# Four edits to a hybrid attention and RWKV-7 layer: key norms on column tiles, v centred early, wd's lower products between its pairs, key rotation as two items

### What does this kernel compute?

```python
u = rms_norm(h, norm_gain[layer])
p = jnp.einsum('btd,dc->btc', u, w_in[layer])
q, k = rotary(...), rotary(...)                     # attention: causal softmax over 256 tokens
y_a = moba_attention(q, k, v) * jax.nn.silu(gate_a)
# RWKV-7: r, k, v, w, a from token-shifted columns of p
kk = kk * lax.rsqrt(jnp.maximum(jnp.sum(kk * kk, axis=-1, keepdims=True), 1e-24))
state = state * w_t + sa[..., None] * (kk_t * a_t) + v_t[..., None] * k_t     # one step per token
y = einsum(state, r_t)
mu = jnp.mean(y, axis=-1, keepdims=True)            # over the 64 channels of a head
var = jnp.mean(jnp.square(y - mu), axis=-1, keepdims=True)
y = (y - mu) * lax.rsqrt(var + GN_EPS) * gn_gain + gn_bias + bonus * v
y_b = y * jax.nn.silu(gate_b)
h = h + concatenate([y_a, y_b]) @ w_out;  out = rms_norm(h, final_gain)
```

### What does the change do?

- The products for wd's lower part (formerly eight after the last pair) stand behind the upper ones of each pair; k's early pieces are used behind pairs 2 and 3 instead of 0 and 1. VectorE also makes the lower part of piece 2.
- The squares become the moving side of four products of 256 columns; head_ind, now 32 columns wide, is the stationary side, and pair p writes partitions 32p to 32p + 31 of one bank. ScalarE copies the sums, two transposes (nT) bring them to tokens. Item ("kn", 0) goes, one item "kn" stands after r 1, "nT" after r 2, and A 1 moves from after r 3 to behind A 0.
- vT's copy goes from ScalarE to VectorE: a sum over each head's 64 channels and v minus a 64th of it.
- center and its constant are gone. ScalarE squares a chunk's output from the bank and copies chunks 0 to 2. One item "yg" on VectorE multiplies the chunks by the gate. var 0 and rstd 0 move ahead of wo 0, spread 0 ahead of wo 1, var 1 ahead of wo 2.
- Rotation is an item per tile; the key's first tile goes ahead of U2 0 and R 0.

```diff
-for _name, _n in (("ident", P), ("head_mean", PAIRS * HEADS), ("center", P), ("head_sum", P), ("gram_mask", P), ("head_ind", 2),
+for _name, _n in (("ident", P), ("head_mean", PAIRS * HEADS), ("head_sum", P), ("gram_mask", P), ("head_ind", 32),
...
-    ("w", "wd", 0), ("on", "dve", "lo", 1), ("take", "wd"),
+    ("w", "wd", 0), ("on", "dve", "lo", 1), ("on", "dve", "lo", 2), ("take", "wd"),
...
-    ("w", "r", 1), ("kn", 0),
-    ("w", "r", 2), ("kn", 1), ("A", 0),
-    ("w", "r", 3), ("A", 1), ("take", "r"), ("rk",), ("rkp",),
+    ("w", "r", 1), ("kn",),
+    ("w", "r", 2), ("nT",), ("A", 0), ("A", 1),
+    ("w", "r", 3), ("take", "r"), ("rk",), ("rkp",),
...
-    ("w", "aq", 3), ("take", "aq"), ("scatter", 3),
+    ("w", "aq", 3), ("rot", "aq", 0), ("rot", "aq", 1), ("scatter", 3),
...
-    ("w", "ak", 3), ("T1", 1), ("U1", 1), ("Y2", 0),
-    ("w", "av", 0), ("U2", 0), ("R", 0), ("take", "ak"),
+    ("w", "ak", 3), ("T1", 1), ("U1", 1), ("rot", "ak", 0), ("Y2", 0),
+    ("w", "av", 0), ("U2", 0), ("R", 0), ("rot", "ak", 1),
...
-    ("w", "gb", 3), ("R", 3), ("take", "gb"), ("PT", 6), ("PT", 7), ("SA", 3), ("mid", 0),
-    ("w", "wo", 0), ("on", "act", "hi", 38), ("PV", 3), ("Yc", 3), ("var", 0), ("rstd", 0),
-    ("w", "wo", 1), ("spread", 0), ("on", "dve", "gn", 0, 0), ("on", "dve", "gn", 0, 1), ("mid", 1), ("on", "act", "hi", 39),
-    ("w", "wo", 2), ("on", "act", "gn", 0, 0), ("on", "act", "gn", 0, 1), ("var", 1), ("on", "act", "hi", 40), ("rstd", 1),
+    ("w", "gb", 3), ("R", 3), ("take", "gb"), ("PT", 6), ("PT", 7), ("SA", 3), ("var", 0), ("rstd", 0),
+    ("w", "wo", 0), ("on", "act", "hi", 38), ("PV", 3), ("Yc", 3), ("yg",), ("spread", 0),
+    ("w", "wo", 1), ("on", "dve", "gn", 0, 0), ("on", "dve", "gn", 0, 1), ("on", "act", "hi", 39), ("var", 1),
+    ("w", "wo", 2), ("on", "act", "gn", 0, 0), ("on", "act", "gn", 0, 1), ("rstd", 1), ("on", "act", "hi", 40),
...
+                elif kind == "kn":
+                    act.wait_ge(thw1_done, 2)
+                    act.wait_ge(cs_done, 2)
+                    copy_out(item, sums, lambda b: b[:, 0:SEQ])
...
-                elif kind == "vT":
-                    if a[0] >= 2:
-                        taken(act, "Yc", a[0] - 2)
-                        taken(act, "St", a[0] - 2)
-                    copy_out(item, sav[C:P, a[0] % 2, :, :], lambda b: b[C:P, :].rearrange("p (h v) -> p h v", h=HEADS))
...
-                    copy_out(item, yc[:, :, a[0] * C:(a[0] + 1) * C], pairs_v)
-                elif kind == "mid":
-                    bank = full_bank(act, item)
-                    A(gn_r[:, a[0], :, :], tiles_v(bank), ACT.Square).then_inc(csq_done, 1)
+                    c = a[0]
+                    y = pairs_v(full_bank(act, item))
+                    A(gn_r[:, c // 2, :, c % 2 * C:(c % 2 + 1) * C], y, ACT.Square).then_inc(csq_done, 1)
+                    if c < CHUNKS - 1:
+                        empty(A(yc[:, :, c * C:(c + 1) * C], y, ACT.Copy), item)
...
-                elif item == ("kn", 1):
-
-                    bank = full_bank(dve, ("kn",))
+                elif kind == "nT":
+
+                    bank = full_bank(dve, item)
                     for cc in range(2):
                         for par in range(2):
-                            src = bank[64 * cc:64 * cc + 64, 0:2 * TT * PAIRS].rearrange("p (t a s) -> p t a s", a=PAIRS, s=2)
+                            src = bank[64 * cc:64 * cc + 64, 0:TT * P].rearrange("p (t a s) -> p t a s", a=PAIRS, s=32)
                             dst = nrm[64 * par:64 * par + 64, :].rearrange("p (t b a) -> p t b a", t=TT, b=2)
                             ins = V.tensor_scalar(dst[:, :, cc, :], src[:, :, :, par], 1e-24, -1.0, ALU.max, ALU.mult)
-                    empty(ins, ("kn",))
-                    taken(dve, "kn")
+                    empty(ins, item)
+                    taken(dve, "nT")
...
-                elif item in (("take", "aq"), ("take", "ak")):
+                elif kind == "rot":
                     dve.wait_ge(rk_prod, 1)
-                    for t in range(TT):
-                        rotate(a[0], t, rot if a[0] == "aq" else rot_k, t + (0 if a[0] == "aq" else TT))
+                    name, t = a
+                    rotate(name, t, rot if name == "aq" else rot_k, t + (0 if name == "aq" else TT))
...
+                elif kind == "vT":
+                    c = a[0]
+                    v = full_bank(dve, item)[C:P, :].rearrange("p (h v) -> p h v", h=HEADS)
+                    V.tensor_reduce(v_sum[C:P, c, :], v, AX.X, ALU.add).then_inc(v_summed, 1)
+                    dve.wait_ge(v_summed, c + 1)
+                    if c >= 2:
+                        taken(dve, "Yc", c - 2)
+                        taken(dve, "St", c - 2)
+                    sums = v_sum[C:P, c, :].unsqueeze(2).to_broadcast([C, HEADS, HEAD])
+                    empty(V.scalar_tensor_tensor(sav[C:P, c % 2, :, :], sums, -1.0 / HEAD, v, ALU.mult, ALU.add), item)
...
-                elif kind == "mid":
-                    t = a[0]
-                    bank = full_bank(dve, item)
+                elif kind == "yg":
+
+                    last = CHUNKS - 1
+                    for c in range(last):
+                        taken(dve, "Yc", c)
                     dve.wait_ge(gb_done, PAIRS)
-                    dve.wait_ge(csq_done, t + 1)
-                    if t:
-                        dve.wait_ge(gn_step, 2)
-                    empty(V.tensor_tensor(yz[:, :, :], tiles_v(bank), g_b[:, :, t * P:(t + 1) * P], ALU.mult), item)
+                    early = yc[:, :, 0:last * C]
+                    V.tensor_tensor(early, early, g_b[:, :, 0:last * C], ALU.mult).then_inc(yc_gated, 1)
+                    dve.wait_ge(csq_done, CHUNKS)
+                    empty(V.tensor_tensor(yc[:, :, last * C:SEQ], pairs_v(full_bank(dve, ("Yc", last))), g_b[:, :, last * C:SEQ],
+                                          ALU.mult), ("Yc", last))
                 elif kind == "rstd":
...
-                    taken(dve, "mid", t)
+                    if t == 0:
+                        dve.wait_ge(yc_gated, 1)
+                    else:
+                        taken(dve, "Yc", CHUNKS - 1)
                     y = full_bank(dve, ("spread", t, j))[:, 0:SEQ].rearrange("p (a v) -> p a v", a=2)
-                    V.tensor_tensor(y, y, yz[:, pairs, :], ALU.mult).then_inc(gn_step, 1)
+                    V.tensor_tensor(y, y, yc[:, pairs, tok], ALU.mult).then_inc(gn_step, 1)
...
-                    for k in range(KC):
-                        pe.wait_ge(u_hi_done, k // 2 + 1)
-                        mm(bank[:, 0:SEQ], h8[:, k, :], u_hi[:, k, :], start=(k == 0), stop=False)
-                        if k in (1, 3):
-                            early = k // 2 + 1
+                    for pair in range(KC // 2):
+                        pe.wait_ge(u_hi_done, pair + 1)
+                        for k in (2 * pair, 2 * pair + 1):
+                            mm(bank[:, 0:SEQ], h8[:, k, :], u_hi[:, k, :], start=(k == 0), stop=False)
+                        if pair == 0:
+                            lo_ready(pe, n)
+                        for k in (2 * pair, 2 * pair + 1):
+                            mm(bank[:, 0:SEQ], l8[:, k, :], u_hi[:, k, :], start=False, stop=False)
+                        if pair >= 2:
+                            early = pair - 1
                             hi_ready(pe, early)
                             for j in range(2):
                                 for i in range(2):
                                     for m in range(2):
                                         ch = (2 * j + m) * P
                                         mm(banks[PLACE[("k", j)][0]][:, m * SEQ:(m + 1) * SEQ], w_hi[early][:, i, ch:ch + P],
-                                           u_hi[:, k - 1 + i, :], start=(k == 1 and i == 0 and m == 0), stop=False,
+                                           u_hi[:, 2 * (early - 1) + i, :], start=(early == 1 and i == 0 and m == 0), stop=False,
                                            skip_group_check=True)
-                    lo_ready(pe, n)
-                    for k in range(KC):
-                        mm(bank[:, 0:SEQ], l8[:, k, :], u_hi[:, k, :], start=False, stop=False)
...
-            def norms(half):
+            def norms():
 
                 bank = free_bank(pe, ("kn",))
-                for p in range(2 * half, 2 * half + 2):
-                    pe.wait_ge(kk_sq, p + 1)
-                    for t in range(TT):
-                        at = 2 * (t * PAIRS + p)
-                        ins = mm(bank[:, at:at + 2], rn[:, p, t * P:(t + 1) * P], cn("head_ind"), start=True, stop=True)
-                if half == 1:
-                    fill(ins, ("kn",))
+                pe.wait_ge(kk_sq, PAIRS)
+                for p in range(PAIRS):
+                    ins = mm(bank[32 * p:32 * p + 32, 0:SEQ], cn("head_ind"), rn[:, p, :], start=True, stop=True)
+                fill(ins, ("kn",))
+
```

(19 more changed lines are left out.)

### What does the profiler show before the change?

The page is one execution under the profiler, slowest core; times in us unless marked ns, Lnnn a source line. Parts: engine busy times, 40 slices in busy tenths (PEclk is TensorE's granted clock), DMA queues, the critical chain, the costliest instruction groups (busy, mean ns, idle before and its releaser), DMA issues.

```text
span 191.3 us, 4860 instructions
## 1 busy us (share of the span) xinstructions
PE 179.6 (94%) x1982; PEld 156.2 (82%) x1982; DVE 117.9 (62%) x284; ACT 96.8 (51%) x184; POOL 91.6 (48%) x54
## 2 busy tenths in 40 slices
PE   7979999999999999999899899999999989999980
PEld 6779999999999987888777678886997967778870
DVE  0898568938727998660225759448146795456672
ACT  4793799754246630436322365652551946261342
POOL 4088538999959440089649007140314228144000
PEclk9999999999999999999999999999999999999998
DMA  6997843657497428795743401603033030800022
GB/s 224 320 347 242 316 141 114 200 189 218 82 232 287 142 64 186 187 287 179 248 146 113 159 5 19 204 9 105 2 115 98 15 110 3 329 0 5 0 110 110
DMA packets 14648, 28.03 MB, mean 147 GB/s; under 512 B 7546, under 2 KB 7930, under 8 KB 14626
## 3 DMA queue, kind: packets, MB, share of 16 engines
q1 hardware_dynamic: 14482, 27.52, 45.9%
q10 hardware_dynamic: 144, 0.20, 0.3%
HBM read 25.88 MB, written 1.84 MB: 145 GB/s over the span
## 4 chain that ended last, share of the span: by engine, by line
PE 81%; DVE 7%; DMA 5%; issue 2%; ACT 2%; POOL 1%; DVEq 0%; ACTq 0%
PE bank L1144 19%; PE bank L1146 18%; PE bank L1145 18%; DMA w_raw<-in_k 3%; PE bank L1348 2%; PE bank L1391 2%; DMA xt<-in_x 2%; DVE tmp_a L998 2%; PE bank L1401 1%; PE bank L1235 1%; PE bank L1208 1%; PE bank L1307 1%; PE bank L1495 1%; PE bank L1367 1%; PE bank L1502 1%
## 5 line engine op out<-in xcount | busy, mean ns | idle before, releaser
L529 POOL TENSOR_TENSOR w_lo<-w_raw,w_hi 128x1024 fp32r<-128x1024 f32 x35 | 85.2, 2446 | 74.9 <-ACT w_hi L561 74.7
L561 ACT ACTIVATE w_hi<-w_raw 128x1024 fp32r<-128x1024 f32 x39 | 41.0, 1057 | 29.7 <-DMA w_raw<-in_ak 12.0
L1144 PE MATMUL bank<-u_hi,w_hi 128*128 128x256 f32 x144 | 41.6, 289 | 0.0
L1145 PE MATMUL bank<-u_hi,w_lo 128*128 128x256 f32 x144 | 40.7, 283 | 0.0
L1146 PE MATMUL bank<-u_lo,w_hi 128*128 128x256 f32 x144 | 40.7, 283 | 0.0
L1144 PEld LDWEIGHTS bank<-u_hi,w_hi 128*128 128x128 f32 x144 | 27.6, 191 | 0.3
L1145 PEld LDWEIGHTS bank<-u_hi,w_lo 128*128 128x128 f32 x144 | 27.6, 192 | 0.0
L1146 PEld LDWEIGHTS bank<-u_lo,w_hi 128*128 128x128 f32 x144 | 27.6, 191 | 0.0
L1144 PE MATMUL bank<-w_hi,u_hi 128*128 128x512 f32 x48 | 19.7, 410 | 0.0
L1145 PE MATMUL bank<-w_hi,u_lo 128*128 128x512 f32 x48 | 18.8, 391 | 0.0
L1146 PE MATMUL bank<-w_lo,u_hi 128*128 128x512 f32 x48 | 18.8, 391 | 0.0
(11 more groups left out here) (211 smaller groups left out, 319.6 us busy)
## 6 DMA issues: line engine op xcount, KB each, us to landing
w_raw<-in_wo SPq DMA_DIRECT2D x8, 512.0 KB, 3.5
w_raw<-in_k SPq DMA_DIRECT2D x4, 512.0 KB, 6.5
w_raw<-in_r SPq DMA_DIRECT2D x4, 512.0 KB, 5.2
w_raw<-in_v SPq DMA_DIRECT2D x4, 512.0 KB, 4.3
w_raw<-in_ga SPq DMA_DIRECT2D x4, 512.0 KB, 4.9
w_raw<-in_aq SPq DMA_DIRECT2D x4, 512.0 KB, 6.8
w_raw<-in_ak SPq DMA_DIRECT2D x4, 512.0 KB, 5.9
w_raw<-in_av SPq DMA_DIRECT2D x4, 512.0 KB, 5.2
```

The lines of the kernel that those rows point to most:

```text
L529: nc.gpsimd.tensor_tensor(w_lo[n % SLOTS][:, :, :], w_raw[n % RAW_SLOTS][:, :, :], w_hi[n % SLOTS][:, :, :].bitcast(f32), ALU.subtract).th ...
L561: A(w_hi[n % SLOTS][:, :, :], w_raw[n % RAW_SLOTS][:, :, :], ACT.Copy).then_inc(hi_done, 1)
L1144: mm(out, a_hi, b_hi, start=first, stop=False, skip_group_check=True)
L1145: mm(out, a_lo, b_hi, start=False, stop=False, skip_group_check=True)
```

### How long did it take before?

| | us |
|---|---|
| median of 3 runs | 193.11 (192.54 to 194.01) |
| profiled execution | 193.22 |
| its span, first to last instruction | 191.3 |
| TensorE busy | 179.6 |
| VectorE, ScalarE, POOL busy | 117.9, 96.8, 91.6 |

### Did it help?

Faster: a run takes 2.9% less time than it did.

The changed kernel takes 187.84 us, the median of 4 runs (186.49 to 188.46), beside 193.0 for the kernel before: the ratio is 0.9713, with a 95% interval of 0.9666 to 0.976. Run once more on another occasion it took 187.08 (5 runs), ratio 0.9705 (0.9642 to 0.9767). Ratios and their intervals are of fast executions alone, which leaves out those more than 1.5% above the fastest of their kernel; medians and ranges are of all. The forecast was 187.8. The profiled execution took 188.46 us (span 186.7), against 193.22 (span 191.3) before. That is 4.76 us less where the sum said 5.4, so the terms are read one by one.

What follows compares the result with a forecast made beforehand. TensorE was taken as the bound, busy 94% of the span with no gap in the last stages. Terms 1.15 + 0.65 + 1.0 - 0.1 + 1.83 + 0.86 = 5.4 off 193.2 gave 187.8 us, own range 187.2 to 188.3.

Steps and rivals of the forecast that it cites:

- Start, -1.15: Start of the kernel: wd's lower products fill TensorE's gaps, u_lo products done by 14.9 instead of 16.05; 1.15 us less.
- Norms, -0.65: Key norms: products and transposes take 0.9 instead of 1.58 us, A products save 0.1, squares' wait costs 0.1; 0.65 less.
- the wait for the squares: Before the key norms: 0.1 us if ScalarE's queue moves, 1.75 if not; the rival, 189.4 us, had chance 0.10.
- if the queue moves by 1.6 to 2.0: ScalarE's queue from piece r 0's copy to the squares: moving that much earlier leaves a 0.1 us wait.
- The bar that I set myself: Sign of being wrong, at the key norms: they wait for the squares over 0.5 us.
- Rotation, -1.0: First solve: the first key rotation uses VectorE's idle time, Y2 1 starts at 107.75 instead of 108.74; 1.0 us less.
- v on VectorE, +0.1: Four solves: centring v takes 1.4 us on VectorE each time, for 0.6 on ScalarE; 0.1 us more in total.
- a wait on v's centring: Sign of being wrong: such a wait appears in TensorE's list.
- No centring product, -1.83: Output chunks: two centring products, 1.73 us, and 0.1 for a group of short products disappear; 1.83 us less.
- the collision, -0.86: Last head: VectorE's last scaling no longer falls behind POOL's split, 0.86 us less; rival that it stays, 188.7, chance 0.27.

Runs made afterwards that it cites:

- padded: Eight more small products among the warm-up: in the changed kernel 192.37 us, ratio 0.9943; in the kernel before 197.46 us, ratio 1.0221.
- held kernels: Load of av's last piece held until T1 0 and U1 0 are done: changed kernel 190.44 us, ratio 0.9783; kernel before 195.27, ratio 1.0119.
- the doubled copy: Kernel before with the third chunk's output copied a second time on ScalarE, result unused: 193.21 us beside 193.62, ratio 0.9979.

### Why the prediction came out

The time was right and most steps held, but one miss was covered by the scatter, and the profiled execution shows it. That the median fell on the forecast to 0.04 us is luck.

- **Start, -1.15: held.** k 0 begins 1.04 earlier and the up projections 1.13. VectorE was in its second split when POOL came at 14.33, as argued; without that split the gain is lost in the time of the whole.
- **Norms, -0.65: -0.45.** The tiles and the transposes cost what was said, 0.57 and 0.31 us (36.70 to 37.01). The term that was too small is the wait for the squares: 0.1 in the sum, 0.48 measured. The rest of the part gave about 0.9 where the sum has 0.75. The step was "if the queue moves by 1.6 to 2.0". The load was issued 2.0 us earlier, but it landed only 1.2 earlier, so the queue moved from 20.31 to 19.11. The bar that I set myself, a wait over 0.5, was all but reached here, and passed on the other occasion (0.56) and in the padded and held kernels (0.88, 0.78): this step missed.
- **Rotation, -1.0: held,** 0.94 in both kernels that have it.
- **v on VectorE, +0.1: held in size,** 0.05 to 0.1. But I had said that a wait on v's centring in TensorE's list would make me wrong, and there is one of 0.5 us before gram 2. It takes the place of an equal one: the gap there was 0.58 us before and is 0.68 now. A name in the list of waits is no cost; the gap is. Without the rotation part v costs more, as the run of that part alone shows.
- **No centring product, -1.83, and the collision, -0.86: held.** (Two passes of 2 x 0.21 are 0.84, not the sum's 0.86; nothing hangs on it.) Together 2.69; the stretch from SA 1 to the end gave 2.72, the part alone 2.69, and the collision by itself 0.91.
- **Missed: instruction fetch.** The sum kept TensorE's "issue" gaps as they were. Between T1 0 and U2 0 they cost 0.58 us more in the profiled execution. With 0.20 of the norms and 0.08 of start and rotation, that makes up the 0.8 between the predicted 5.4 and the 4.63 of the table, to some hundredths. The four executions took 186.49 to 188.46 us, and the profiled one is the longest. Whether the shorter ones stalled less is not shown, as they have no trace.

### What carries over to other kernels?

Look at which transfer or queue an operation's input hangs on, and don't let a load that is issued earlier count as landed earlier by as much. Where two engines lock each other out, ask who starts first: 0.3 us of delay on a third engine was worth 0.9 us here. And count instructions as a resource: where hundreds of short products stand together, leaving a few instructions out or putting a few in ahead of them, or shifting a load, moves time by microseconds, so a small edit should be judged by its own stretch and not by the total alone.

### What did the hardware show?

TensorE's instructions come in transfers of 16 KB, one per 256 instructions. TensorE can go on 2.2 to 2.5 us after such a transfer starts, and the start lags behind the entry into the previous block by up to 4.63 us while weights are being loaded. Everywhere else in the 14 traces a block lasts 7.4 us and more, and no such stop is seen; the three blocks around the small products hold 1.3 to 4.8 us of work, and TensorE stands still for up to 2.77 us. That the weights' loads lengthen the lag is shown by the held load, 0.88 us against 3.30 and 2.75, and 0.97 against 2.56. That nothing else does is not shown: at record 2497 of the padded kernel before it is 3.00 us (113.79 to 116.79) with the DMA engines at 0.00. Through which queue or engine the loads act isn't shown either. The Trainium skill, "Runtime: NRT & Kernel Launch", Instruction fetch mechanics, also has blocks of 16 KiB with 256 instructions, fetched while the current one runs, and calls the cost of a boundary mostly hidden. The block size agrees with the traces; the cost at these three boundaries does not.

The granted clock can fall to half, 1.2 GHz, during or after such a stop, and it was back at full 3.4 us later, in the padded kernel before 6.8 us later. It fell in all six traces that have a stop of 1.89 us or more (1.89, 2.04, 2.05, 2.59, 2.68 and 2.77 us). Below that it goes both ways: it fell after one of 1.25 us, with the doubled copy, and not after 1.34, 1.41, 1.45 or the changed kernel's 1.67. With v centred alone it fell at 111.7, where only waits of 0.87 and 0.50 us for VectorE came shortly before. What decides it was not settled.
